# Moving operand rows shifted by 64 bytes in SBUF: h with 256 columns, hidden rows with 512

### What does this kernel compute?

```python
def conv_ffn(x, w_in, conv_w, conv_b, w_out):
    a, b = jnp.split(x @ w_in, 2, axis=-1)
    a = causal_dwconv(a, conv_w, conv_b)
    return (jax.nn.gelu(a) * b) @ w_out

def first_block(...):
    ...
        h = h + conv_ffn(rmsnorm(h, ffn_norm_g[layer]), ffn_w_in[layer], ffn_conv_w[layer],
                         ffn_conv_b[layer], ffn_w_out[layer])
    return rmsnorm(h, final_norm_g)
```

### What was edited?

The allocations of h grow by 128 columns (512 bytes) each, and so do those of the hidden rows. Two views of h replace the one before: stages of the 512 column layer read it from column 0, those with 256 columns of their own from column 16, 64 bytes in. Layer 1 of the dual model reads only the second view, also where its keys and values take 512 columns of it. The hidden rows start at column 0 with 256 columns and at column 16 with 512. Everything that writes or reads them takes the view of its width. Buffers behind them move by multiples of 512 bytes. Instructions and their order are the same.

```diff
-        h_hi = sb("h_hi", [P, KD, S2], F32R)
-        h_lo = sb("h_lo", [P, KD, S2], F32R)
+        h_rows = [sb(n, [P, KD * S2 + 128], F32R) for n in ("h_hi", "h_lo")]
+        h_at = {n: [v[:, at:at + KD * S2].rearrange("p (k t) -> p k t", t=S2) for v in h_rows] for n, at in ((S, 16), (S2, 0))}
...
-        hid_hi = sb("hid_hi", [P, KF1 * S], F32R)
-        hid_lo = sb("hid_lo", [P, KF1 * S], F32R)
+        hid_hi = sb("hid_hi", [P, KF1 * S + 128], F32R)
+        hid_lo = sb("hid_lo", [P, KF1 * S + 128], F32R)
...
-        hidden_end = 2 * KF1 * S
+        hidden_end = 2 * (KF1 * S + 128)
...
-        f_hidden = [v[:].rearrange("p (c t) -> p c t", t=S) for v in (hid_hi, hid_lo)]
-        m_hidden = [v[:].rearrange("p (c t) -> p c t", t=S2) for v in (hid_hi, hid_lo)]
+        f_hidden = [v[:, 0:KF1 * S].rearrange("p (c t) -> p c t", t=S) for v in (hid_hi, hid_lo)]
+        m_hidden = {n: [v[:, at:at + KF1 * S].rearrange("p (c t) -> p c t", t=S2) for v in (hid_hi, hid_lo)] for n, at in ((S, 0), (S2, 16))}
...
-        m_c = (part(14464, D), a_c[1])
+        m_c = (part(14592, D), a_c[1])
...
             def h_(k, a, b):
-                return [v[:, k, a:b] for v in (h_hi, h_lo)]
+                return [v[:, k, a:b] for v in state["h"]]
...
             def dual(l):
                 N = S2 if l == 0 else S
+                state["h"] = h_at[N]
...
-                hidden_out(f"out{l}", KD, [h_hi, h_lo], N, lambda k: pe.wait_ge(h_ready, hr.next()))
+                hidden_out(f"out{l}", KD, h_at[N], N, lambda k: pe.wait_ge(h_ready, hr.next()))
...
-                    hidden_out(f"mlp_out{l}{p}", 2 * units, m_hidden, N, lambda k: hidden_there(f"mlp{l}{p}", k))
+                    hidden_out(f"mlp_out{l}{p}", 2 * units, m_hidden[N], N, lambda k: hidden_there(f"mlp{l}{p}", k))
```

More of the change, by code:

```diff
@@ L574, in both_sums @@
                             pool.wait_ge(ctx_full, k + 1)
-                            nc.gpsimd.tensor_copy(h_hi[:, k, S:S2], ctx_t[:, k % 2, :]).then_inc(pool_step, 1)
+                            nc.gpsimd.tensor_copy(h_at[S2][0][:, k, S:S2], ctx_t[:, k % 2, :]).then_inc(pool_step, 1)
                             pool.wait_ge(pool_step, pstep.next())
-                            nc.gpsimd.tensor_tensor(h_lo[:, k, S:S2], ctx_t[:, k % 2, :], h_hi[:, k, S:S2].bitcast(F32), ALU.subtract).then_inc(ctx_h_ready, 1)
+                            nc.gpsimd.tensor_tensor(h_at[S2][1][:, k, S:S2], ctx_t[:, k % 2, :], h_at[S2][0][:, k, S:S2].bitcast(F32), ALU.subtract).then_inc(ctx_h_ready, 1)
             pool.wait_ge(operand_ready, KL)
@@ L611, in _ @@
                 for p, units in (("a", HALF_A), ("b", HALF_B)):
-                    split_hidden(f"mlp_in{l}{p}", units, m_prod, m_hidden, N)
+                    split_hidden(f"mlp_in{l}{p}", units, m_prod, m_hidden[N], N)
                 sum_squares(f"mlp_out{l}b", KD - 1, N)
@@ L617, in _ @@
         def _(pe):
-            state = {"release": None, "closing": None}
+            state = {"release": None, "closing": None, "h": h_at[S]}
             squares, hr, taken = Count(), Count(), Count()
@@ L1137, in h_norm @@
                     act.wait_ge(scaled_ready, scaled_c.next())
-                    go(h_hi[:, k, 0:S], scaled[:, k % 8, :], ACT.Copy).then_inc(h_rounded, 1)
+                    go(h_at[S][0][:, k, 0:S], scaled[:, k % 8, :], ACT.Copy).then_inc(h_rounded, 1)
             def token_squares(N, ready):
@@ L1151, in shifted @@
                     act.wait_ge(scaled_ready, scaled_c.next())
-                    go(h_hi[:, k, s * S:(s + 1) * S], scaled[:, slot + n % (8 - slot), :], ACT.Identity,
+                    go(h_at[S if l else S2][0][:, k, s * S:(s + 1) * S], scaled[:, slot + n % (8 - slot), :], ACT.Identity,
                        bias=mods[:, l, shift + k, s:s + 1]).then_inc(h_rounded, 1)
@@ L1213, in scaled_hi @@
                 after(stage)(k)
-                go(h_hi[:, k, 0:S], x[:, k, 0:S], ACT.Copy, scale=gain(k)).then_inc(h_rounded, 1)
+                go(h_at[S][0][:, k, 0:S], x[:, k, 0:S], ACT.Copy, scale=gain(k)).then_inc(h_rounded, 1)
             def ffn(l):
@@ L1406, in dual @@
                     freed(f"branch{l}2", m % 4, m // 4)
-                    go(h_hi[:, m, 0:N], a_y[:, m, 0:N], ACT.Copy).then_inc(h_rounded, 1)
+                    go(h_at[N][0][:, m, 0:N], a_y[:, m, 0:N], ACT.Copy).then_inc(h_rounded, 1)
                 for g in range(KD * KD // JOB):
@@ L1455, in spread_root, with h_tiles @@
                 dve.wait_ge(root_spread, spreads.next())
-            def h_tiles(tiles, gain, root, bias=None, slot=0, mid=None):
+            def h_tiles(tiles, gain, root, to, bias=None, slot=0, mid=None):
+                h_hi, h_lo = to
                 slots = 8 - slot
@@ L1484, in h_norm @@
                 inverse(N)
-                h_tiles([(k, 0) for k in range(KD)], gain, rs)
+                h_tiles([(k, 0) for k in range(KD)], gain, rs, h_at[S])
             def rest_job(job, turn):
@@ L1527, in scaled_lo @@
                 dve.wait_ge(h_rounded, rounded.next())
-                V.scalar_tensor_tensor(out=h_lo[:, k, 0:S], in0=x[:, k, 0:S], scalar=gain(k), in1=h_hi[:, k, 0:S].bitcast(F32),
+                V.scalar_tensor_tensor(out=h_at[S][1][:, k, 0:S], in0=x[:, k, 0:S], scalar=gain(k), in1=h_at[S][0][:, k, 0:S].bitcast(F32),
                                        op0=ALU.mult, op1=ALU.subtract).then_inc(h_ready, 1)
@@ L1809, in dual_tiles @@
             def dual_tiles(tiles, which, l, slot=0, mid=None):
-                h_tiles(tiles, lambda k, s: gn[:, which, s, k:k + 1], psO, lambda k, s: mods[:, l, 24 * which + k, s:s + 1], slot, mid)
+                h_tiles(tiles, lambda k, s: gn[:, which, s, k:k + 1], psO, h_at[S if l else S2], lambda k, s: mods[:, l, 24 * which + k, s:s + 1], slot, mid)
             def both_roots():
@@ L1930, in dual @@
                             dve.wait_ge(h_rounded, rounded.next())
-                            V.tensor_tensor(h_lo[:, m - 2, 0:N], a_y[:, m - 2, 0:N], h_hi[:, m - 2, 0:N].bitcast(F32), ALU.subtract).then_inc(h_ready, 1)
+                            V.tensor_tensor(h_at[N][1][:, m - 2, 0:N], a_y[:, m - 2, 0:N], h_at[N][0][:, m - 2, 0:N].bitcast(F32), ALU.subtract).then_inc(h_ready, 1)
                         if m >= KD:
```

### What does the profiler show before the change?

How to read it: one execution, slowest core, us unless ns; L and a number is a source line. 1 busy time by engine, 2 the same in 40 slices (tenths; PEclk the granted TensorE clock), 3 DMA queues, 4 the chain that set the end, 5 groups by cost and what they waited for, 6 DMA issues and landing times.

```text
span 2231.2 us, 33708 instructions
## 1 busy us (share of the span) xinstructions
PE 2086.1 (93%) x12860; PEld 1797.5 (81%) x12860; DVE 1530.8 (69%) x2851; ACT 843.7 (38%) x1337; POOL 385.1 (17%) x342
## 2 busy tenths in 40 slices
PE   7899999879999799988899989999998898999998
PEld 6799999748999678746576578888887875999998
DVE  7668898395889669876887973383277966356554
ACT  4634444273444332375312232212213337434443
POOL 0003334002334510000000032201233000003222
PEclk9999999889999899999999999999998999999999
DMA  6355565304546422102455433243243210434552
GB/s 235 119 189 189 188 246 211 139 1 153 188 187 246 146 92 94 57 1 82 164 226 198 177 125 114 94 182 120 94 152 151 107 73 15 156 143 185 187 186 94
DMA packets 46988, 318.10 MB, mean 143 GB/s; under 512 B 5008, under 2 KB 8080, under 8 KB 9488
## 3 DMA queue, kind: packets, MB, share of 16 engines
q1 hardware_dynamic: 45568, 309.58, 37.3%
q0 software_dynamic: 1296, 6.82, 0.9%
HBM read 315.33 MB, written 1.05 MB: 142 GB/s over the span
## 4 chain that ended last, share of the span: by engine, by line
PE 61%; DVE 26%; ACT 5%; issue 4%; DMA 2%; POOL 1%; DVEq 1%; SPq 0%; ACTq 0%; POOLq 0%
PE ps L625 58%; DVE ps L1509 8%; DVE w_lo L1489 7%; ACT arena L1115 3%; DMA ring<-wstream 2%; PE ps L870 2%; DVE arena L1645 1%; DVE arena L1643 1%; ACT w_hi L1115 1%; DVE small L1687 1%; DVE arena L1707 1%; DVE ps L1641 1%; DVE ps L1654 1%; ACT L1115 1%; DVE ps L1676 1%
## 5 line engine op out<-in xcount | busy, mean ns | idle before, releaser
L625 PE MATMUL ps<-h_hi,w_hi 128*128 128x256 f32 (+1 forms) x2616 | 846.8, 324 | 30.8 <-DVE h_lo L1476 12.4
L625 PE MATMUL ps<-h_lo,w_hi 128*128 128x256 f32 (+1 forms) x2616 | 835.7, 319 | 0.0
L625 PE MATMUL ps<-h_hi,w_lo 128*128 128x256 f32 (+1 forms) x2616 | 835.1, 319 | 0.0
L1489 DVE TENSOR_TENSOR w_lo<-ring,w_hi 128x1024 fp32r<-128x1024 f32 x433 | 553.2, 1287 | 367.3 <-ACT w_hi L1115 366.1
L1115 ACT ACTIVATE w_hi<-ring 128x1024 fp32r<-128x1024 f32 x433 | 450.1, 1054 | 562.9 <-PE ps L625 451.7
L625 PEld LDWEIGHTS ps<-h_hi,w_hi 128*128 128x128 f32 x2616 | 505.0, 193 | 70.8 <-issue 20.7
L625 PEld LDWEIGHTS ps<-h_lo,w_hi 128*128 128x128 f32 x2616 | 505.4, 193 | 33.9 <-issue 1.2
L625 PEld LDWEIGHTS ps<-h_hi,w_lo 128*128 128x128 f32 x2616 | 505.1, 193 | 33.1
L1115 ACT ACTIVATE arena<-ps 128x512 f32<-128x512 f32 (+2 forms) x246 | 140.7, 575 | 464.4 <-PE ps L625 417.2
L1509 DVE SCALAR_TENSOR_TENSOR ps<-ring,arena 128x512 f32<-128x512 f32 x384 | 269.9, 773 | 0.0
L625 PE MATMUL ps<-arena,ring 128*128 128x256 f32 (+2 forms) x840 | 216.6, 419 | 19.4 <-DMA ring<-wstream 7.6
(11 more groups left out here) (177 smaller groups left out, 1748.9 us busy)
## 6 DMA issues: line engine op xcount, KB each, us to landing
ring<-wstream SPq DMA_DIRECT2D x290, 1024.0 KB, 4.8
arena<-c_in POOLq DMA_DIRECT2D x7, 512.0 KB, 4.7
arena<-rpb POOLq DMA_DIRECT2D x2, 1536.0 KB, 8.0
x<-x_in SPq DMA_DIRECT2D x2, 1024.0 KB, 12.1
out<-arena SPq DMA_DIRECT2D x8, 128.0 KB, 2.0
cst<-consts SPq DMA_DIRECT2D x1, 928.0 KB, 12.0
prm<-params SPq DMA_DIRECT2D x1, 580.0 KB, 10.7
ring<-wstream SPq DMA_DIRECT2D x1, 512.0 KB, 3.6
```

The source lines that it names most:

```text
L625: ins = nc.tensor.matmul(*a, **k)
L1489: V.tensor_tensor(w_lo[:, job % SPLITS, :], raw_job(job), w_hi[:, job % SPLITS, :].bitcast(F32), ALU.subtract).then_inc(weights_ready, 1)
```

### What were the times without the change?

| | before |
|---|---|
| time, median of 3 | 2236.74 us (2236.55 to 2238.92) |
| profiled execution, its own time | 2233.08 us |
| its span | 2231.2 us |
| TensorE matmul busy | 2086.1 us (93%) |
| TensorE weight load busy | 1797.5 us (81%) |
| VectorE busy | 1530.8 us (69%) |
| ScalarE busy | 843.7 us (38%) |
| GpSimd busy | 385.1 us (17%) |
| chain that ended last, TensorE's share | 61% |
| chain that ended last, VectorE's share | 26% |
| mean granted TensorE clock | 0.968 |

### Faster or slower?

Change in run time: -0.22%.

| | before | after |
|---|---|---|
| time, median of 20 runs each | 2237.05 us (2232.98 to 2241.59) | 2232.46 us (2226.76 to 2236.12) |
| ratio, 95% interval | 1 | 0.9978 (0.9970 to 0.9986) |
| profiled execution, its own time | 2233.08 us | 2233.14 us |
| its span | 2231.2 us | 2231.3 us |
| mean granted TensorE clock | 0.968 | 0.965 |

The kernel is 4.6 us faster, where 31 us were forecast. The two profiled executions happen to be level, so they show where time moved and not the net gain.

A forecast was written before the change was run, and what follows sets the result against it. It took TensorE to bound the kernel where the change acts, by matmul count times start spacing. 32.3 plus 3.7 less some 1 us left 35; 85 to 90%, about 31 us, gave 2206 us, range 2197 to 2228.

The forecast's parts named there:

- the 35 us that it added up: Whole kernel: 32.3 us for h at 256 columns plus 3.7 us for hidden rows at 512, less some 1 us.
- TensorE's spacing of starts depends on where the operand rows stand: Projections reading h or hidden rows: where moving rows start sets spacing, 120 against 114 ns at 256 columns.
- the 7 ns forecast: Hidden rows at 512 columns: 3 x 176 matmuls each 7 ns closer, 3.7 us in all.
- The rival: h at 256 columns: 64 bytes give no gain, all its matmuls 1 or 2 ns slower, 2245 us; slower given 0.06.
- two placements: h's start is good for 512 columns and bad for 256, the hidden rows' the reverse; 64 bytes swap them.
- The forecast's main term: h at 256 columns: 3 x 1,792 matmuls times 6 ns, 32.3 us.
- 85 to 90% of the gain: Share of 35 us that arrives, about 31 us; none where VectorE or the stream of weights sets the pace.
- about 1 us in the last layer's keys: Layer 1's key projections, reading 512 columns from the shifted h, lose some 1 us.

### Why was the prediction wrong?

31 us were forecast, 4.6 came. Some 20 us of the 35 us that it added up rested on a spacing that h, the input rows of the projections, does not have with 256 columns at 64 bytes; of the 15.3 us that the matmuls did gain in spacing, 4.6 reached the end.

**That TensorE's spacing of starts depends on where the operand rows stand, and that 64 bytes move it: right.** The spacing of starts is the mean time from one matmul's start to the next. The hidden rows with 512 columns fell from 233.3 to 226.7 ns, the 7 ns forecast; h with 256 columns fell from 120.0 to 117.8 ns. With the allocations grown and every start left alone the kernel took 2236.68 us, level with before. The rival, that 64 bytes make h's matmuls 1 or 2 ns slower (2245 us), did not come about.

**That there are two placements, and that 64 bytes bring h with 256 columns into the hidden rows' 113 or 114 ns: wrong, and the main cause of the outcome.** The forecast's main term was 3 x 1,792 matmuls times 6 ns, 32.3 us; with the measured 2.2 ns it is 11.8 us, so 20 us of the forecast never existed. There are at least four levels (113.4, 117.8, 118.7 and 120.0 ns). By the sizes and places of the buffers the hidden rows stand 192 bytes further than the weights in a line of 512 bytes, and h stood at 0; the change put h at 64. That the hidden rows got their 7 ns is in part luck: their step went from 192 to 256 bytes, and the premise that put it level with h's step, two places that 64 bytes swap, was false. With h at 192 bytes its matmuls did start 113.3 ns apart in a projection of the last layer, and the kernel took 2222.68 us where the kernel before took 2235.91 in the same comparison, ratio 0.9936 (0.9915 to 0.9958): 13 us, against the 4.6 of the change.

**That 85 to 90% of the gain lies on the path: wrong.** About 30% of the measured gain in spacing came through. Windows in which TensorE is 100% busy were read as windows in which it sets the pace. In the two convolutional feed-forwards, with 2,304 of the 5,376 matmuls, VectorE is level with it: TensorE is busy without a gap in their input projections, and VectorE never waits for it there either. Of the 5.1 us (2,304 x 2.2 ns) nothing came through: input and output projection took 201.1 us before and 201.6 us after, 213.3 and 213.4 us in the second. VectorE in both kernels, in the windows of the first one's input and output:

```profile
core 0: us, PE busy (x) PEld busy (x) DVE busy (x) ACT busy (x) POOL busy (x), PEclk, DMA share, GB/s
147.00:277.00 130.00, 130.00 (x1082) 129.75 (x1081) 115.36 (x183) 55.62 (x71) 44.24 (x44) 1.00 0.50 183
281.00:341.00 60.00, 59.04 (x511) 58.70 (x510) 56.29 (x104) 28.56 (x31) 19.90 (x15) 1.00 0.72 264
```

```profile
147.00:277.00 130.00, 130.00 (x1102) 129.68 (x1101) 115.28 (x184) 55.50 (x71) 44.21 (x44) 1.00 0.52 185
281.00:341.00 60.00, 57.80 (x487) 57.11 (x486) 56.13 (x105) 27.76 (x31) 19.90 (x15) 1.00 0.71 264
```

TensorE's count rises in the first window and falls in the second, VectorE's busy time stands still in both. Of the 2.7 us that the output projection got longer, some 0.8 are waits of TensorE for VectorE's `w_lo` (1.3 us before, 2.1 after) and some 1.4 a slower spacing of its own hidden rows (576 matmuls, 115.0 to 117.5 ns). That spacing is not what held the stage: with the allocations alone grown it was 116.1 ns and the two projections took 201.3 us, with h at 192 bytes 116.7 ns and 201.5 us. VectorE's waits in the first window after the change name no matmul of TensorE; these are all:

```profile
DVE arena L1645 <- DVE ps L1643: 4.5, 19, 0.3
DVE arena L1622 <- DVE ps L1656: 3.8, 18, 0.2
DVE w_lo L1491 <- ACT w_hi L1116: 0.8, 1, 0.8
DVE arena L1647 <- DVE arena L1647: 0.8, 5, 0.2
DVE arena L1647 <- DVE arena L1645: 0.6, 4, 0.2
```

With VectorE's work in these stages (taps and dot products) narrowed to 64 columns in both kernels, the input and output projection together took 198.0 us before and 195.5 us after: the gain is there once VectorE doesn't hold it. Of the second feed-forward 0.9 us came through then, 200.7 to 199.8 us. In the second output projection with 512 columns the 1.6 us went into a longer wait too, 3.9 to 5.4 us, for squares behind VectorE's dot products; there VectorE as the cause is read from the timeline and not tested.

**That nothing else moves but about 1 us in the last layer's keys: wrong, by some microseconds.** Those 120 matmuls went from 226.6 to 229.2 ns, 0.3 us. The projections that load h as the stationary operand and stream the weights at 512 columns lost too, from 227 to 233 ns, which was not forecast: 96 matmuls of values in the last layer and 48 in the attention of the first model, 0.9 us.

**The sum with measured terms.** 11.8 us for h and 3.5 us for the hidden rows make 15.3. Off go 5.1 us in the feed-forwards, 1.6 in that output projection, 1.2 in the 512 column forms, and 1.2 in the last layer's first input projection, which went from 71.3 to 71.2 us instead of falling by 1.3. That leaves 6 us; 4.6 us were measured.

**The clock, a term that the prediction did not have.** TensorE's mean granted clock over the recorded runs was 0.9667 of full speed before (19 runs; 0.9664 in 11 others) and 0.9649 after (20 runs); it was 0.9667 with the allocations alone, 0.9664 with the hidden rows alone (10 runs each) and 0.9652 with h at 192 bytes (4 runs). So it was lower where h had moved. 0.0018 of the span is about 4 us, an upper bound of what it cost, as TensorE doesn't set the pace everywhere. In the two profiled executions, 0.968 and 0.965, the bound is 6.7 us, and they are level in time. Stages that read neither moved rows of h nor hidden rows got longer there: the first input projection of layer 0 took 77.6 us before and 79.6 after (of which 1.0 us is a longer wait for VectorE), and the last layer's attention from 1828 to 1893 us lost 2.3 us:

```profile
core 0: us, PE busy (x), PEclk, DMA share, GB/s
766.00:846.00 80.00, 75.62 (x325) 0.95 0.26 99
1828.00:1893.00 65.00, 53.82 (x342) 0.97 0.00 1
```

```profile
core 0: us, PE busy (x), PEclk, DMA share, GB/s
766.00:846.00 80.00, 75.14 (x312) 0.93 0.28 99
1828.00:1893.00 65.00, 54.54 (x325) 0.92 0.00 1
```

(TensorE busy with its matmuls, then granted clock, DMA share and GB/s; before, then after.) The last layer's first input projection lost part of its gain in the same way: the granted clock was 0.91 from 2032 to 2052 us before and 0.83 after, and 28 gaps between starts were far above the rest where 20 were. Why the clock is lower with h moved isn't shown, and so the split of the last microseconds stays open.

### What carries over to other kernels?

Before a gain in matmul spacing is multiplied by its count, look for who waits for TensorE in each stage: where the next busiest engine never does, as VectorE here, TensorE at 100% isn't the pace, and its gain is handed back in the next stage. A little slack elsewhere (ScalarE's split of weights waited 10.1 us for TensorE) is used up at once (0.2 us after). And do not infer the effect of a start address from two places that differ in more than the step you make: here 0 and 192 bytes were seen, and 64 was neither. Try several starts in one kernel, a different one in each stage, and read the spacing stage by stage. And compare the granted clock over all runs before a rest of a few microseconds is explained.

### What did the runs show of the hardware?

- At the 2.4 GHz level, split fp32r matmuls with 256 columns start 113.4, 117.8, 118.7 or 120.0 ns apart, by the start of h in a 512 byte line (192, 64, 128 and 0 bytes), and 512 columns mostly 226.7 or 233.3 ns. Moving buffers by multiples of 512 bytes left h's spacing at 120.0 ns; whether 256 bytes would do isn't told, as 0 and 256 bytes gave the same and 128 and 384 mostly so, but 64 and 192 were not compared with 320 and 448. In cycles at 2.4 GHz 113.3 ns is 272, 120.0 is 288, 226.7 is 544 and 233.3 is 560: steps of 16. 117.8 ns is the mean of one 113.3 and two 120.0, but no trace row shows the three products of a tile apart by that much, so the pattern is a guess. The Trainium skill, page "TensorE: Matmul & The Clock Gate", section "Back-to-back issue gap", gives 262 cycles for 256 columns and 518 for 512 at the full clock, for the gap of a matmul without its weight load; the trace of these pairs of weight load and matmul has 272 at best and 544, and the measurement decides here.
- Both operands' places seem to count. Where h is loaded as the stationary operand and the weights stream, moving h by 64 bytes took the spacing from 227 to 233 ns, though the streaming rows stayed. The Trainium skill, page "TensorE: Matmul & The Clock Gate", section "Step-by-step: what each phase is for", says that loading weights takes no read bandwidth from the running matmul; these rows don't measure bandwidth, but they show that the place of either operand changes the spacing; the mechanism stays open. Whether the distance between both operands or each place by itself decides wasn't tried.
- At 192 bytes there are two levels, 113.4 and 117.8 ns, and a run of matmuls stays on one. In the output projection of the first feed-forward before the change it was 113 ns for 216 matmuls, then 118 ns for 216 more, then 113 ns again, each time from a wait for weights on; in the kernel after with VectorE's work narrowed, the last layer's hidden rows ran at 117.8 ns throughout, in all other traces at 113.4, and 48 matmuls of h at 64 bytes at 113.4 instead of 117.8. What picks the level wasn't found.
